# A squared-ReLU MLP by halves of its inner features, with six weight slots

**Profile.** How to read it: one execution, slowest core, us unless ns; L and a number is a source line. 1 busy time by engine, 2 the same in 40 slices (tenths; PEclk the granted TensorE clock), 3 DMA queues, 4 the chain that set the end, 5 groups by cost and what they waited for, 6 DMA issues and landing times.

```text
span 4266.7 us, 52035 instructions; the slowest of 8 cores (4230.9 to 4266.7 us)
## 1 busy us (share of the span) xinstructions
PE 3300.7 (77%) x17963; PEld 1512.3 (35%) x18244; DVE 2063.3 (48%) x3667; ACT 1435.0 (34%) x2316; POOL 217.1 (5%) x267
## 2 busy tenths in 40 slices
PE   1598786667999787789985577799955578887996
PEld 0133343344444342234432222244423333333442
DVE  0244154545555423345555532445475555555557
ACT  0333535554114444531144457521322110104121
POOL 1000000000100000000000000000001100000000
PEclk8566898889999898999998789999977689998998
DMA  9312424004853404155521010285325625336211
GB/s 183 99 51 64 112 45 56 1 1 78 135 85 50 114 9 87 60 95 85 85 45 38 1 22 1 48 124 86 51 60 100 116 96 135 112 103 109 40 30 59
DMA packets 232917, 306.16 MB, mean 72 GB/s; under 512 B 16466, under 2 KB 201203, under 8 KB 232404
## 3 DMA queue, kind: packets, MB, share of 16 engines
q0 software_dynamic: 182000, 220.15, 30.3%
q1 hardware_dynamic: 50660, 82.67, 6.2%
HBM read 449.97 MB, written 32.57 MB: 113 GB/s over the span
## 4 chain that ended last, share of the span: by engine, by line
PE 56%; DVE 12%; issue 10%; DMA 10%; ACT 10%; DVEq 0%; SPq 0%; ACTq 0%; POOL 0%; POOLq 0%
PE psall L477 17%; PE psall L491 15%; PE psall L1656 5%; ACT PT L1978 4%; PE psall L1240 3%; PE psall L959 3%; PE psall L1703 2%; DMA ring<-ada_w 2%; PE psall L974 2%; DMA ring<-hy_w_in 2%; PE psall L1758 2%; PE psall L1767 2%; ACT hT L602 1%; PE psall L1784 1%; DVE lnst L762 1%
## 5 line engine op out<-in xcount | busy, mean ns | idle before, releaser
L491 PE MATMUL psall<-hT,ring 128*128 128x512 bf16 x3005 | 677.2, 385 | 51.5 <-DMA ring<-mlp_w 20.0
L477 PE MATMUL psall<-ring,uT 128*128 128x512 bf16 x3009 | 677.2, 384 | 33.3 <-DVE x L735 22.7
L727 DVE TENSOR_TENSOR psall<-psall,gate_bc 128x512 f32<-128x512 f32 x480 | 320.5, 695 | 501.5 <-PE psall L477 498.7
L1978 ACT ACTIVATE PT<-psall 128x1024 bf16<-128x1024 f32 (+1 forms) x480 | 471.0, 1007 | 267.5 <-PE psall L1703 194.6
L618 ACT ACTIVATE r<-psall 128x512 f32<-128x512 f32 x384 | 228.6, 595 | 860.2 <-PE psall L491 449.3
L491 PEld LDWEIGHTS psall<-hT,ring 128*128 128x128 bf16 x3072 | 302.0, 99 | 418.2 <-issue 72.2
L477 PEld LDWEIGHTS psall<-ring,uT 128*128 128x128 bf16 x3072 | 302.3, 99 | 403.2 <-issue 54.8
L1656 PE MATMUL psall<-ring,hT 128*128 128x512 bf16 x1390 | 349.7, 400 | 31.8 <-DVE rtB L2093 9.6
L735 DVE TENSOR_TENSOR x<-psall,x 128x512 f32<-128x512 f32 x480 | 302.2, 682 | 7.8 <-DVE psall L727 0.5
L838 DVE TENSOR_TENSOR uT<-r 128x512 bf16<-128x512 f32 x224 | 155.1, 692 | 265.8 <-ACT r L618 265.8
L1767 PE MATMUL psall<-PT,V 128*64 128x512 bf16 (+1 forms) x704 | 130.8, 387 | 112.0 <-ACT PT L1978 66.8
(11 more groups left out here) (189 smaller groups left out, 3680.9 us busy)
## 6 DMA issues: line engine op xcount, KB each, us to landing
ring<-mlp_w POOLq DMA_DIRECT2D x64, 1024.0 KB, 12.2
ring<-ada_w POOLq DMA_DIRECT2D x48, 1024.0 KB, 16.8
ring<-hy_w_in POOLq DMA_DIRECT2D x18, 1024.0 KB, 10.9
ring<-Cm POOLq DMA_DIRECT2D x12, 1024.0 KB, 7.9
ring<-Sm POOLq DMA_DIRECT2D x12, 1024.0 KB, 7.5
tab<-tabs_scr SPq DMA_DIRECT2D x32, 384.0 KB
Ht<-Hscr SPq DMA_DIRECT2D x96, 128.0 KB
Hscr<-hst SPq DMA_DIRECT2D x80, 128.0 KB
```

The lines of the kernel that those rows point to most:

```text
L477: m = pe.matmul(k.ps[:, b, :], lhsT=lhs(kc), rhs=slot[:, kc, :], start=(kc == 0), stop=(kc == 7))
L491: m = pe.matmul(k.ps[:, b, :], lhsT=slot[:, kc, mb * 128:(mb + 1) * 128], rhs=k.hT[:, kc, tb * 512:(tb + 1) * 512], start=(kc == 0), stop= ...
L727: vec.tensor_tensor(k.ps[:, b, :], k.ps[:, b, :], k.gate_bc[:, g, h * 512:(h + 1) * 512], ALU.mult).then_inc(*k.vec_did.up("og", key, t, h))
L1978: act.activation(a.PT[:, n % 4, :, 0:width], k.ps[:, b:b + 2, 0:width], AF.Exp, scale=0.125).then_inc(*k.act_did.up("P", i, blk, n))
```

**Timings so far.**

| | before |
|---|---|
| median of 3 runs | 4284.66 us (4280.64 to 4579.77) |
| profiled execution | 4267.78 us, span 4266.7 us |
| busy: TensorE, VectorE, ScalarE | 77%, 48%, 34% |
| mean granted clock of the cores | 0.881 to 0.886 |
| chain that ended last | TensorE 56%, VectorE 12%, issue 10%, DMA 10%, ScalarE 10% |

**Computes.**

```python
D_MODEL = 1024; D_FF = 4096; DEPTH = 4
def squared_relu_mlp(h, w1, w2):
    return jnp.square(jax.nn.relu(h @ w1)) @ w2
for i in range(DEPTH):
    mod = split(silu(c) @ ada_w[i] + ada_b[i], 6)       # shift, scale, gate, twice; for context and latent
    x = layer_norm(DN_ALPHA * x + mod[2] * mixer_i(modulate(x, mod[0], mod[1])))
    x = layer_norm(DN_ALPHA * x + mod[5] * squared_relu_mlp(modulate(x, mod[3], mod[4])))
```

**Patch.** The MLP works by halves of 2048 inner features. uT doubles, and one slot of ring2 goes, so that the MLP has six slots. A down product is sixteen matmuls into one bank from two w2 pieces; gate and addition are done twice per tile and column half, not four times. The first half's down products run one column half after the other, two w2 pieces at a time; the second half's run tile by tile with four pieces. ScalarE squares only the first four blocks; those of the last quarter go to VectorE. In the last stage gates and sums go tile by tile, and transpositions of pairs 0 to 3 come after tiles 5, 7, 9 and 11.

```diff
@@ -248,9 +248,9 @@
     k.lnmv = sbuf(k, "lnmv", [128, 4, 4], F32)
     base = k.cursor
 
-    k.uT = sbuf(k, "uT", [128, 8, T], BF16)
+    k.uT = sbuf(k, "uT", [128, 16, T], BF16)
     k.r32 = sbuf(k, "r32", [128, 2, 512], F32)
-    k.ring2 = sbuf(k, "ring2", [128, 3, 8, 512], BF16)
+    k.ring2 = sbuf(k, "ring2", [128, 2, 8, 512], BF16)
     k.arow = sbuf(k, "arow", [2, 512], F32)
 
     k.kind = {}
@@ -339,7 +339,7 @@
 ALL7 = (0, 1, 2, 3, 4, 5, 6)
 ALL8 = (0, 1, 2, 3, 4, 5, 6, 7)
 MIX_SLOTS = (0, 1, 2, 3)
-MLP_SLOTS = (0, 1, 2, 3, 4, 5, 6)
+MLP_SLOTS = (0, 1, 2, 3, 4, 5)
 
 
 def slot_view(k, w):
@@ -493,15 +493,15 @@
         m.then_inc(*k.pe_did.up("u", i, c, tb, mb))
 
 
-def mlp_ups(fb):
-
-    if fb == 0:
-        return [(0, 0), (0, 1), (1, 0), (1, 1), (0, 2), (1, 2)]
-    return [(cc, tb) for cc in range(2) for tb in range(3)]
-
-
-def squared_by_act(fb, tb):
-    return fb == 3 or (fb == 0 and tb < 2)
+def mlp_ups(hb):
+
+    if hb == 0:
+        return [(0, 0), (0, 1), (1, 0), (1, 1), (0, 2), (1, 2)] + [(c, tb) for c in (2, 3) for tb in range(3)]
+    return [(c, tb) for c in range(4, 8) for tb in range(3)]
+
+
+def squared_by_act(c, tb):
+    return c < 2 and tb < 2
 
 
 def late_pairs(i):
@@ -509,62 +509,66 @@
     return (5,) if i == 3 else (4, 5)
 
 
-def pe_down(k, i, fb, t, ws):
+def pe_down(k, i, hb, t, h, ws):
+
     pe = k.pe
     tb = t // 4
-    pe.wait_ge(*(k.act_did if squared_by_act(fb, tb) else k.vec_did).at("u", i, 2 * fb + 1, tb, 3))
-    for h in range(2):
-        pe_out(k, (2 + 2 * i, fb), t, h, lambda kc: k.uT[:, kc, t * 128:(t + 1) * 128], ws[h])
-        if t == NT - 1:
-            k.pe_did.also("w", ws[h])
+    key = (2 + 2 * i, hb)
+    pe.wait_ge(*k.vec_did.at("u", i, 4 * hb + 3, tb, 3))
+    if hb == 0 and tb < 2:
+        pe.wait_ge(*k.act_did.at("u", i, 1, tb, 3))
+    b = k.banks.take(ALL7, "o", key, t, h)
+    pe.wait_ge(*free_bank(k, "o", key, t, h))
+    for r in range(2):
+        w = ws[(r, h)]
+        slot = slot_view(k, w)
+        pe.wait_ge(*landed(k, w))
+        for kc in range(8):
+            m = pe.matmul(k.ps[:, b, :], lhsT=k.uT[:, 8 * r + kc, t * 128:(t + 1) * 128], rhs=slot[:, kc, :],
+                          start=(r == 0 and kc == 0), stop=(r == 1 and kc == 7))
+    m.then_inc(*k.pe_did.up("o", key, t, h))
+    if t == NT - 1:
+        for r in range(2):
+            k.pe_did.also("w", ws[(r, h)])
 
 
 def pe_mlp(k, i):
     pe = k.pe
     hs = 2 + 2 * i
     last = i == DEPTH - 1
-    for fb in range(3):
-        w1 = {}
-        for cc, tb in mlp_ups(fb):
-            if cc not in w1:
-                w1[cc] = k.weights.take(MLP_SLOTS, ("mlp_w1", i, 0, 512 * (2 * fb + cc)), gate=i)
-            if (fb, cc, tb) == (0, 0, 2):
+    w1 = {}
+    for hb in range(2):
+        for c, tb in mlp_ups(hb):
+            if c not in w1:
+                w1[c] = k.weights.take(MLP_SLOTS, ("mlp_w1", i, 0, 512 * c), gate=i)
+            if (c, tb) == (0, 2):
                 for p in late_pairs(i):
                     for half in range(2):
                         pe_hT(k, 1 + 2 * i, p, half)
-            pe_up(k, i, 2 * fb + cc, tb, w1[cc])
+            pe_up(k, i, c, tb, w1[c])
             if tb == 2:
-                k.pe_did.also("w", w1[cc])
+                k.pe_did.also("w", w1[c])
                 if not last:
-                    pe_ada(k, i + 1, 3 * fb + cc, MLP_SLOTS, i)
-        w2 = [k.weights.take(MLP_SLOTS, ("mlp_w2", i, fb * 1024, h * 512), gate=i) for h in range(2)]
-        for t in range(NT):
-            pe_down(k, i, fb, t, w2)
-        k.pe_did.also("mlp_o", i, fb)
+                    pe_ada(k, i + 1, c + 2 * hb, MLP_SLOTS, i)
+        if hb == 0:
+            for h in range(2):
+                w2 = {(r, h): k.weights.take(MLP_SLOTS, ("mlp_w2", i, r * 1024, h * 512), gate=i) for r in range(2)}
+                for t in range(NT):
+                    pe_down(k, i, 0, t, h, w2)
+                if not last:
+                    pe_ada(k, i + 1, 4 + h, MLP_SLOTS, i)
+            k.pe_did.also("mlp_o", i, 0)
+    w2 = {(r, h): k.weights.take(MLP_SLOTS, ("mlp_w2", i, 2048 + r * 1024, h * 512), gate=i) for h in range(2) for r in range(2)}
+    for t in range(NT):
+        for h in range(2):
+            pe_down(k, i, 1, t, h, w2)
         if not last:
-            pe_ada(k, i + 1, 3 * fb + 2, MLP_SLOTS, i)
-    w1 = [k.weights.take(MLP_SLOTS, ("mlp_w1", i, 0, 512 * (6 + cc)), gate=i) for cc in range(2)]
-    w2 = [k.weights.take(MLP_SLOTS, ("mlp_w2", i, 3072, h * 512), gate=i) for h in range(2)]
-    for tb in range(4):
-        if tb < 3:
-            for cc in range(2):
-                pe_up(k, i, 6 + cc, tb, w1[cc])
-                if tb == 2:
-                    k.pe_did.also("w", w1[cc])
-        if tb > 0:
-            if tb == 2 and not last:
-                for p in (0, 1):
-                    pe_hT(k, hs, p, 0)
-                    pe_hT(k, hs, p, 1)
-            for t in range(4 * tb - 4, 4 * tb):
-                pe_down(k, i, 3, t, w2)
-        if tb > 0 and not last:
-            pe_ada(k, i + 1, 8 + tb, MLP_SLOTS, i)
+            if t in (3, 7):
+                pe_ada(k, i + 1, 10 + t // 4, MLP_SLOTS, i)
+            if t % 2 == 1 and t >= 5:
+                pe_hT(k, hs, t // 2 - 2, 0)
+                pe_hT(k, hs, t // 2 - 2, 1)
     k.pe_did.also("mlp", i)
-    if not last:
-        for p in (2, 3):
-            pe_hT(k, hs, p, 0)
-            pe_hT(k, hs, p, 1)
 
 
 
@@ -605,9 +609,8 @@
     k.banks.leave(k.act_did, "hT", hs, p, half)
 
 
-def act_up(k, i, fb, cc, tb):
+def act_up(k, i, c, tb):
     act = k.act
-    c = 2 * fb + cc
     for mb in range(4):
         b = k.banks.of("u", i, c, tb, mb)
         r = k.r_seq
@@ -617,19 +620,11 @@
             act.wait_ge(*(k.act_did if k.r_by[r - 2] else k.vec_did).at("r", i, r - 2))
         act.activation(k.r32[:, r % 2, :], k.ps[:, b, :], AF.Relu).then_inc(*k.act_did.up("r1", i, r))
         k.banks.leave(k.act_did, "u", i, c, tb, mb)
-        k.r_by.append(squared_by_act(fb, tb))
-        if squared_by_act(fb, tb):
+        k.r_by.append(squared_by_act(c, tb))
+        if squared_by_act(c, tb):
             act.wait_ge(*k.act_did.at("r1", i, r))
-            if fb > 0:
-                act.wait_ge(*k.pe_did.at("mlp_o", i, fb - 1))
-            act.activation(k.uT[:, cc * 4 + mb, tb * 512:(tb + 1) * 512], k.r32[:, r % 2, :], AF.Square).then_inc(*k.act_did.up("u", i, c, tb, mb))
+            act.activation(k.uT[:, c * 4 + mb, tb * 512:(tb + 1) * 512], k.r32[:, r % 2, :], AF.Square).then_inc(*k.act_did.up("u", i, c, tb, mb))
             k.act_did.also("r", i, r)
-
-
-def act_norm(k, hs, p, last):
-    act_rstd(k, hs, p)
-    if not last:
-        act_xnb(k, hs, p)
 
 
 def act_mlp(k, i):
@@ -637,24 +632,19 @@
     last = i == DEPTH - 1
     handed_over(k, k.act, i)
     k.r_seq, k.r_by = 0, []
-    for fb in range(3):
-        for cc, tb in mlp_ups(fb):
-            if (fb, cc, tb) == (0, 0, 2) and i == 3:
+    for hb in range(2):
+        for c, tb in mlp_ups(hb):
+            if (c, tb) == (0, 2) and i == 3:
                 for half in range(2):
                     act_hT(k, 1 + 2 * i, 5, half)
-            act_up(k, i, fb, cc, tb)
-    for tb in (0, 1):
-        for cc in range(2):
-            act_up(k, i, 3, cc, tb)
-    act_norm(k, hs, 0, last)
-    for cc in range(2):
-        act_up(k, i, 3, cc, 2)
-    for p in range(1, 6):
-        act_norm(k, hs, p, last)
+            act_up(k, i, c, tb)
+    for p in range(6):
+        act_rstd(k, hs, p)
         if not last:
-            for done in {1: (0, 1), 2: (), 3: (2,), 4: (3,), 5: ()}[p]:
-                act_hT(k, hs, done, 0)
-                act_hT(k, hs, done, 1)
+            act_xnb(k, hs, p)
+            if p >= 2:
+                act_hT(k, hs, p - 2, 0)
+                act_hT(k, hs, p - 2, 1)
 
 
 
@@ -827,35 +817,42 @@
     last = i == DEPTH - 1
     handed_over(k, vec, i)
     r = 0
-    for fb in range(4):
-        for cc, tb in mlp_ups(fb):
+    for hb in range(2):
+        for c, tb in mlp_ups(hb):
             for mb in range(4):
-                if not squared_by_act(fb, tb):
+                if not squared_by_act(c, tb):
                     rr = k.r32[:, r % 2, :]
                     vec.wait_ge(*k.act_did.at("r1", i, r))
-                    if fb > 0:
-                        vec.wait_ge(*k.pe_did.at("mlp_o", i, fb - 1))
-                    vec.tensor_tensor(k.uT[:, cc * 4 + mb, tb * 512:(tb + 1) * 512], rr, rr, ALU.mult).then_inc(*k.vec_did.up("u", i, 2 * fb + cc, tb, mb))
+                    if hb > 0:
+                        vec.wait_ge(*k.pe_did.at("mlp_o", i, 0))
+                    vec.tensor_tensor(k.uT[:, (c % 4) * 4 + mb, tb * 512:(tb + 1) * 512], rr, rr, ALU.mult).then_inc(*k.vec_did.up("u", i, c, tb, mb))
                     k.vec_did.also("r", i, r)
                 r += 1
-            if tb == 2 and fb < 3 and not last:
-                vec_ada(k, i + 1, 3 * fb + cc)
-        if fb == 0:
```

(32 more changed lines are left out.)

**Estimate beforehand.** It took TensorE to bound each MLP's middle and VectorE its end; 29 + 69 + 12 - 10 - 8 = 92 us off 4284.66 gave 4193 us, range 4155 to 4245.

**Effect.** New time over old: 0.9722, so faster.

The changed kernel took 4160.22, 4160.79 and 4170.03 us, against 4280.64 and 4284.66 us of the kernel before: a ratio of 0.9722, 95% interval 0.969 to 0.9755, so 119 us less. (Further executions of both kernels fell into the chip's slower state; all ratios here leave such runs out.) The profiled execution took 4170.03 us, with a span of 4169.0 us on core 3. By the mean over the eight cores the span fell from 4249.0 to 4145.2 us.

A forecast was written before the change was run, and what follows sets the result against it.

The forecast's parts named there:

- what the first three MLPs gain: Ends of the first three MLPs: about 10 us of waits and 13 us of late mixer start less each, 69 in all.
- a weight wait of 12 us that was to go: Start of the third MLP: its first piece moves to a slot free early and saves a wait of 12.08 us.
- 10 us that the mixers were to lose: Mixers after the first and third MLP: held second-matrix pieces prevent loading ahead, about 5 us each beyond the VectorE tail.
- 8 us of new waits: Small new bank and transposition waits, place not given: a loss of 8 us.
- The middle of the MLP gains nothing from fewer gates and additions: Middle of each MLP: TensorE-bound, so removing 265 us of VectorE gate and add work, mostly hidden there, brings nothing by itself.
- The last layer gains 17 us of waits and 12 us of tail, 29 us: End of the last MLP: 17 us of TensorE's bank waits and 12 us of VectorE's tail go, 29 us less.
- the slots would starve the MLPs: Mixers and MLPs: 11 exposed landings of 12 us, 132 less the 92, about 4325 us; slower by over 2%: 0.05.

**Why the prediction was right in its mechanism and short in its sum.**

**The main cause.** The kernel became 119 us faster (ratio 0.9722) because in the last block of each MLP VectorE now keeps up with TensorE. A pair of token tiles there costs VectorE 13.3 us (gate, addition, statistics, normalisation) and used to come with 32 matmuls, 6.9 us; with a half it comes with 64 matmuls in sixteens, 13.8 us. Putting a half only at the end of each MLP gave the whole gain (0.9737), a half only at the start gave none (1.0006). Each of the first three MLPs became 28 us shorter, the last 25.5 us, in all 110 us by the medians over the cores. Of each 28 us, 14 came off the time to TensorE's last product and 14 off VectorE's tail behind it (29.6 to 15.6 us). TensorE's waits in the last quarter of the first MLP of the kernel before, from its timeline (the row at 1388.92 us, with 1.62 us, is the fourth):

```profile
1349.49 1.25 PE L465 MATMUL psall<-ident_sb,xnb 128*128 128x128 bf16 x16 [3.97 <-ACT xnb L589]
...
1374.24 8.66 PE L477 MATMUL psall<-ring,uT 128*128 128x512 bf16 x31 [2.83 <-DVE x L735]
1385.41 1.89 PE L477 MATMUL psall<-ring,uT 128*128 128x512 bf16 x8 [2.50 <-DVE arow L702]
```

They are 10.9 us: 7.0 for a bank that VectorE had yet to free and 4.0 for ScalarE's normalised copy. None of them is left in the changed kernel.

**Where the prediction failed, in short.** The step that was sized too small is what the first three MLPs gain: 69 us forecast, 84 measured. Three smaller terms were wrong in what they said would happen: a weight wait of 12 us that was to go, 10 us that the mixers were to lose, and 8 us of new waits. They nearly cancel (12 - 10 - 8 = -6), so the sum is better than its small terms; that is luck.

**The middle of the MLP gains nothing from fewer gates and additions: right.** With quarters put back into the first half the four MLPs took 376.6, 374.5, 373.8 and 354.4 us, no longer than the changed kernel's 376.6, 378.4, 374.7 and 354.8. The 265 us of VectorE work that the change was said to remove are a count times the mean of one; by the page gates and additions were busy 622.7 us before and 385.3 us after, 237 us less, and as squares moved from ScalarE to VectorE, VectorE's busy time fell by 165 us (2063 to 1898 us). The number of passes counts only in the last block: when the last half's products went in eights into two banks, each with a gate and an addition, the four MLPs took 70 us longer than with sixteens in one bank, since a pair then takes VectorE 18.1 us against 13.8 us of matmuls.

**The last layer gains 17 us of waits and 12 us of tail, 29 us: right, a little high.** Its MLP fell from 380.3 to 354.8 us: 16.1 us up to the last down product and 9.4 us behind it. The tail of 10.5 us was forecast as 11; but the 22.8 us that it was taken from ran to the end of the span, 2.9 us behind VectorE's last instruction, and VectorE's own tail was 19.9 us.

**The other three gain 10 us of waits and 13 us of tail each, 69 us in all: too small.** They gained 28.0, 28.3 and 27.7 us, 84 in all. The waits were summed only where a row showed one of over 1 us, 10.9 us in the first MLP; the time to TensorE's last product fell by 13.8 us there, with TensorE as busy in it as before (354.25 and 353.79 us on the slowest cores). The 3 us between stand in no row of over 1 us. The tail gave 14.0 where 13 was forecast.

**The third MLP loses its weight wait of 12.08 us: wrong.** The piece did land early, but TensorE then waited 8.15 us at the same place for VectorE to free the bank of an output product, so only 3.9 us were saved there. The timeline of TensorE in the changed kernel has it in one row:

```profile
2698.69 1.87 PE L491 MATMUL psall<-hT,ring 128*128 128x512 bf16 x4 [8.15 <-DVE x L725]
```

From VectorE's end of the second MLP to this product it was 492.8 us before and 493.8 us after. A wait that is removed uncovers the next one: with one slot fewer in the kernel before, and nothing else changed, 5.37 us of bank wait were left, eight products later.

**Four pieces of the second weight matrix (w2) held to the end cost 10 us at the next mixers: too large.** The wait for the weights came, but under VectorE's tail. These are TensorE's rows at the starts of the second and the fourth mixer (the first answers to the row of the kernel before at 1417.48 us):

```profile
1392.50 19.04 PE L1653 MATMUL psall<-ring,hT 128*128 128x512 bf16 x80 [11.57 <-DMA ring<-na_w_qkv]
...
3065.64 7.88 PE L1174 MATMUL psall<-hT,ring 128*128 128x256 bf16 x56 [6.32 <-DMA ring<-hy_w_in]
```

TensorE waited 11.57 us for the first piece, until 1392.50 us, while VectorE was in the norm of the MLP until 1395.60 us. The stretches of the second and the fourth mixer went from 427.1 to 430.8 us and from 721.2 to 719.7 us, 2 us in all, and one core differs from another by more: the first of them ran from 424.4 to 431.7 us over the cores before and from 424.1 to 430.9 us after. Something may be lost there all the same: in the experiments with a half at either end of the MLP that stretch took 433.9 to 437.2 us, in those with quarters alone 424.4 and 428.6 us. With the half at the start only two w2 pieces are held to the end, and it took 435.7 us; so four held pieces can't be the whole reason, and the cause stays open.

**8 us of new bank and transposition waits: didn't come behind the down products.** They had 0.0 us of idle time before them. The new bank wait is the 8.15 us just told, ahead of the third MLP's up products.

**The sum.** 29 + 69 + 12 - 10 - 8 = 92 us was forecast; the stages show 25.5 + 84 = 110 us in the MLPs, less 3 us by which the stretches between them grew, and the timed runs 119. The interval of the ratio, 0.969 to 0.9755, is 105 to 133 us, so the stages lie inside it. The forecast that gates and additions would not matter in the middle and the pace of a pair would in the end held.

**The rivals.** That the slots would starve the MLPs, for 4325 us, is refuted: the kernel before with six slots was no slower (0.9963). That the order alone pays (all up products first, then tile by tile) is refuted too: in the kernel before, with its quarters, it made the four MLPs 5 us shorter in sum. Order and size work together, though: the last half in the new order but with two banks per sum kept 40 of the 110 us, and the single bank is the other 70. No run had a last half with up and down products in turn, so how the 40 us divide between order and size isn't known, nor what it is worth that ScalarE no longer squares in the last block.

**What to carry to other kernels.**

Where one engine has fixed work per tile at the end of a stage (here norm statistics and normalisation) and another feeds it, compare the two for the same tiles in that last block alone: for a pair of tiles 6.9 against 13.3 us was the main part of this case, though VectorE was busy for only 48% of the span. A larger last block of accumulation moves work of the feeding engine beside the fixed work; the same enlargement at the start of the MLP was worth nothing here (1.0006), where the feeding engine ran dense. And before a removed wait is booked, look for what would have ended the idle time a moment later.

**What the runs showed of the hardware.**

- Back to back, VectorE's 128 x 512 operations in float32 with an operand in PSUM start 0.60 us apart, while each is shown with 0.68 to 0.70 us: two gates and the next group's first start lie 1.20 us apart (4152.19 to 4153.39 us in VectorE's timeline of the changed kernel), so a chain is sized by its starts and not by the mean of one. The Trainium skill, VectorE: DVE Perf Modes, section on the TRN2 errata, has (N + 151) / 0.96 ns for a float32 tensor_tensor, 691 ns at N = 512; the rows agree with 0.69 to 0.70 us for one gate, and the page of the changed kernel with a mean of 696 ns.
- VectorE's lag at the end of a stage. In the last layer, where nothing follows the MLP, VectorE finished 19.9 us behind the last down product with quarters and eight matmuls to a bank, 21.4 us with the same quarter and all up products ahead of it, 10.5 us with sixteen matmuls to a bank, and 11.7 us with twice eight in two banks, though it had the most work for a pair there (18.1 us). That TensorE can run ahead only as far as seven banks reach, and that this limits the lag, is a reading: no run changed the number of banks.
